# Six pairs of modulation quanta: channel tiles scaled and added by GpSimd, rows added by TensorE with ones

## What was changed

For pairs 2 to 7 GpSimd multiplies each of the 8 channel tiles (128 partitions x 512 columns, both quanta of the pair) by the condition's value of each partition and adds the eight products. It does so once for the latent and once for the context condition (pairs 2 to 5), or for the latent alone (pairs 6 and 7). TensorE then adds over the partitions with a 128x32 tile of ones. The copy by ScalarE and the transposes work on 256 columns instead of 512, and VectorE's sum over groups becomes one addition of the bias. GpSimd issues the DMAs of these six pairs. The pairs' slots are now 6, 8, 12, 15, 18, 21, 23 and 25.

```diff
-ADA_SLOTS = list(range(6, 21, 2))
+ADA_SLOTS = [6, 8, 12, 15, 18, 21, 23, 25]
+ADA_LOAD = {8: 0, 12: 1}
+POOL_PAIRS = range(2, 8)
+LATENT_PAIRS = (6, 7)
...
@@ SyncE's loads
-                if r - 2 in ADA_OF_SLOT:
-                    for n in ada_pair(ADA_OF_SLOT[r - 2]):
+                if r in ADA_LOAD:
+                    for n in ada_pair(ADA_LOAD[r]):
                         load_ada(n)
...
@@ GpSimd
+            def load_pair(j):
+                if j == 2:
+                    pool.wait_ge(ada_summed, ADA_FIRST)
+                else:
+                    pool.wait_ge(proj_done, G1_OF[("ada", 1 if j == 3 else j - 2)] + 1)
...
+                for part in range(2):
+                    tiles = slice(4 * part, 4 * part + 4)
+                    pool.dma_start(pair_raw(j)[:, tiles, :], src[:, tiles, :]).then_inc(pair_in[part][j % 2], 16)
+            def scaled(dst, j, k, a):
+                return step(nc.gpsimd.tensor_scalar(dst, pair_raw(j)[:, k, :], cond[:, k, a:a + 1], 0.5, ALU.mult, ALU.mult))
+            def folded(raw_k):
+                for n in (4, 2, 1):
+                    pool.wait_ge(pool_step, steps[0])
+                    for k in range(n):
+                        last = nc.gpsimd.tensor_tensor(raw_k[:, k, :], raw_k[:, k, :], raw_k[:, n + k, :], ALU.add)
+                        if n > 1:
+                            step(last)
+                last.then_inc(pair_summed, 1)
+            pool.wait_ge(cond_set, 1)
+            load_pair(2)
+            pool.wait_ge(n_hi, 2 * KT)
+            pool.wait_ge(n_lo, 2 * KT)
+            for j in POOL_PAIRS:
+                for k in range(KT):
+                    if k % 4 == 0:
+                        pair_landed(j, k // 4)
+                    if k == 4 and j + 1 in POOL_PAIRS:
+                        load_pair(j + 1)
+                    if j in LATENT_PAIRS:
+                        scaled(pair_raw(j)[:, k, :], j, k, 0)
+                        continue
+                    if k > 1:
+                        pool.wait_ge(pool_step, added)
+                    product = scaled(pair_acc(j) if k == 0 else rs[:], j, k, 0)
+                    pool.wait_ge(pool_step, product)
+                    if k:
+                        added = step(nc.gpsimd.tensor_tensor(pair_acc(j), pair_acc(j), rs[:], ALU.add))
+                    scaled(pair_raw(j)[:, k, :], j, k, 1)
+                folded(pair_raw(j))
...
@@ ScalarE: ada_pair_evacuate
+                if j in POOL_PAIRS:
+                    nc.scalar.activation(pair_rows, bank(g)[:, 0:2 * P], ACT.Copy).then_inc(freed["act"], 1)
...
@@ VectorE: ada_pair_finish, and the order of its evacuations
+                if j in POOL_PAIRS:
+                    pair_terms(bank(g), q // 12, 2 * (q % 12)).then_inc(freed["dve"], 1)
...
-                    if L0_CHUNKS[s - 1][0] == "bz":
+                    if L0_CHUNKS[s - 1][0] in ("az", "bz"):
                         l0_evacuate(s - 1)
...
@@ TensorE: condition_pair
+                if j in POOL_PAIRS:
+                    pe.wait_ge(pair_summed, j - 1)
+                    for half in range(2):
+                        for a in range(2):
+                            c = 2 * half + a
+                            rows = pair_raw(j)[:, 0, :] if a or j in LATENT_PAIRS else pair_acc(j)
+                            last = nc.tensor.matmul(bank(g)[32 * c:32 * c + 32, 0:2 * P], ones[:, 0:32],
+                                                    rows[:, 2 * P * half:2 * P * half + 2 * P], start=True, stop=True)
+                    last.then_inc(proj_done, 1)
+                    return
...
@@ TensorE: condition_pair_turn
+                rows = pair_rows if j in POOL_PAIRS else tanh[:, 1, :]
+                for e in range(2 if j in POOL_PAIRS else 4):
+                    last = nc.tensor.transpose(bank(g)[:, P * e:P * e + P], rows[:, P * e:P * e + P], ident)
```

More of the change, by code:

```diff
@@ L175, with ada_slot, ada_use, ada_before @@
 ADA_QUANTUM = [4, 0, 5, 1, 6, 2, 7, 3] + list(range(ADA_FIRST, ADA_ALL))
-ADA_SLOTS = list(range(6, 21, 2))
+ADA_SLOTS = [6, 8, 12, 15, 18, 21, 23, 25]
 ADA_OF_SLOT = {s: j for j, s in enumerate(ADA_SLOTS)}
+ADA_LOAD = {8: 0, 12: 1}
+POOL_PAIRS = range(2, 8)
+LATENT_PAIRS = (6, 7)
+def ada_slot(n):
+    return n % 2 if n >= ADA_FIRST else n % NADA_RAW
+def ada_use(n):
+    return n // NADA_RAW + 1 if n < ADA_FIRST else (n - ADA_FIRST) // 2 + 3
+def ada_before(n):
+    return n - NADA_RAW if n < ADA_FIRST + 2 else n - 2
 def ada_pair(j):
@@ L544, in build_program @@
         ada_summed, ada_copied, ada_turned, ada_set = sem("ada_summed"), sem("ada_copied"), sem("ada_turned"), sem("ada_set")
+        pair_in = [[sem(f"pair_in{part}{ring}") for ring in range(2)] for part in range(2)]
+        pair_summed, pool_step = sem("pair_summed"), sem("pool_step")
         amod_set = sem("amod_set")
@@ L659, in ada_bank, with pair_raw, pair_acc @@
             return (sc[:, 1, :], ac[:, :])[n % 2]
+        pair_rings = [ada_raw[:, 2 * ring:2 * ring + 2, :, :].rearrange("p a k m -> p (a k m)")
+                      .rearrange("p (k m) -> p k m", k=KT) for ring in range(2)]
+        pair_rows = cond32[:].rearrange("p k m -> p (k m)")
+        def pair_raw(j):
+            return pair_rings[1 - j % 2]
+        def pair_acc(j):
+            return ntmp[:, 2 * (j % 2):2 * (j % 2) + 2, :].rearrange("p a n -> p (a n)")
         def sums_ready(n):
@@ L761, in load_ada @@
                 if n >= NADA_RAW:
-                    sp.wait_ge(*sums_ready(n - NADA_RAW))
+                    sp.wait_ge(*sums_ready(ada_before(n)))
                 q = ADA_QUANTUM[n]
@@ L767, in load_ada @@
                     tiles = slice(4 * half, 4 * half + 4)
-                    sp.dma_start(ada_raw[:, n % NADA_RAW, tiles, :], src[:, tiles, :])\
-                        .then_inc(ada_in[half][n % NADA_RAW], 16)
+                    sp.dma_start(ada_raw[:, ada_slot(n), tiles, :], src[:, tiles, :])\
+                        .then_inc(ada_in[half][ada_slot(n)], 16)
             for r in range(HELD):
@@ L813, in _, with step @@
             pool.memset(eps_ln[:], LN_EPS).then_inc(eps_set, 1)
+            steps = [0]
+            def step(ins):
+                steps[0] += 1
+                ins.then_inc(pool_step, 1)
+                return steps[0]
+            def load_pair(j):
[3 more added lines that the diff above has]
+                    pool.wait_ge(proj_done, G1_OF[("ada", 1 if j == 3 else j - 2)] + 1)
+                q = ADA_QUANTUM[ada_pair(j)[0]]
+                c0 = ADA_COLS * (q % 12)
+                src = t["ada_w"][q // 12].rearrange("(k p) m -> p k m", p=P)[:, :, c0:c0 + 2 * ADA_COLS]
+                for part in range(2):
+                    tiles = slice(4 * part, 4 * part + 4)
+                    pool.dma_start(pair_raw(j)[:, tiles, :], src[:, tiles, :]).then_inc(pair_in[part][j % 2], 16)
@@ new lines, in pair_landed @@
+            def pair_landed(j, part):
+                pool.wait_ge(pair_in[part][j % 2], 16 * (j // 2))
+            def scaled(dst, j, k, a):
[8 more added lines that the diff above has]
+                last.then_inc(pair_summed, 1)
@@ L887, in ada_pair_evacuate @@
                 act.wait_ge(*pair_turned(j - 1))
-                nc.scalar.activation(tanh[:, 1, :], bank(g), ACT.Copy).then_inc(freed["act"], 1)
+                if j in POOL_PAIRS:
+                    nc.scalar.activation(pair_rows, bank(g)[:, 0:2 * P], ACT.Copy).then_inc(freed["act"], 1)
+                else:
+                    nc.scalar.activation(tanh[:, 1, :], bank(g), ACT.Copy).then_inc(freed["act"], 1)
             def modulated_hi(pair, part):
@@ L1474, in ada_pair_finish, with pair_terms @@
                 proj_ready(dve, g, None)
-                ada_terms(bank(g), q // 12, 2 * (q % 12), 4).then_inc(freed["dve"], 1)
+                if j in POOL_PAIRS:
+                    pair_terms(bank(g), q // 12, 2 * (q % 12)).then_inc(freed["dve"], 1)
+                else:
+                    ada_terms(bank(g), q // 12, 2 * (q % 12), 4).then_inc(freed["dve"], 1)
+            def pair_terms(turned, layer, m0):
+                col = V_ADAB + NADA * layer + m0
+                bias = vec[:, col:col + 4].rearrange("p (h e a) -> p h e a", h=2, a=1).broadcast_to([P, 2, 2, 2])
+                parts = turned[:, 0:2 * P].rearrange("p (e h a q) -> p h e a q", e=2, h=2, a=2)[:, :, :, :, 0]
+                dst = mod[:, layer, m0:m0 + 4, :].rearrange("p (h e) a -> p h e a", h=2)
+                return nc.vector.tensor_tensor(dst, parts, bias, ALU.add)
             def ada_terms(turned, layer, m0, n):
@@ L1654, in _ @@
                         ada_pair_finish(ADA_OF_SLOT[s - 1])
-                    if L0_CHUNKS[s - 1][0] != "bz":
+                    if L0_CHUNKS[s - 1][0] not in ("az", "bz"):
                         l0_evacuate(s - 1)
@@ L2180, in condition_sums @@
                 for half in range(2):
-                    pe.wait_ge(ada_in[half][n % NADA_RAW], 16 * (n // NADA_RAW + 1))
```

(8 more changed lines are left out.)

## The computation

```python
def adaln_terms(cond, w_ada, b_ada):          # cond [.., 1024], w_ada [1024, 3072]
    m = jax.nn.silu(cond) @ w_ada + b_ada
    return jnp.split(m, 3, axis=-1)
...
    for li in range(DEPTH):                   # DEPTH = 2
        shift_l, scale_l, gate_l = adaln_terms(c, ada_w[li], ada_b[li])
        shift_c, scale_c, gate_c = adaln_terms(c_ctx, ada_w[li], ada_b[li])
        xl = rms_norm(h_lat, norm_w[li]) * (1.0 + scale_l[:, None, :]) + shift_l[:, None, :]
        xc = rms_norm(h_ctx, norm_w[li]) * (1.0 + scale_c) + shift_c
        ...
        h_lat = h_lat + gate_l[:, None, :] * out_l
        if need_ctx:                          # li < DEPTH - 1
            h_ctx = h_ctx + gate_c * out_c
```

## Baseline

| | |
|---|---|
| time, median of 3 | 1055.14 us (1054.93 to 1055.58) |
| span of the profiled execution | 1052.2 us (the time beside it is the median above, 1055.14 us) |
| TensorE matmul busy | 1032.1 us (98%) |
| VectorE busy | 733.7 us (70%) |
| ScalarE busy | 591.1 us (56%) |
| GpSimd busy | 2.6 us, 10 instructions |
| share of the chain that ended last | PE 90%, DVE 6%, ACT 2% |
| DMA | 165.38 MB, mean 157 GB/s |

### One profiled run, no edit

One profiled execution on the slowest core, in us unless ns is written; L12 is line 12 of the kernel. 1 busy time (PEld: TensorE's weight loads), 2 busy tenths in 40 slices (PEclk: granted clock), 3 DMA queues, 4 the chain that ended last, 5 costly groups with the idle time before them and its releaser, 6 DMA issues.

```text
span 1052.2 us, 17814 instructions
## 1 busy us (share of the span) xinstructions
PE 1032.1 (98%) x6745; PEld 879.4 (84%) x6745; DVE 733.7 (70%) x1569; ACT 591.1 (56%) x1188; POOL 2.6 (0%) x10
## 2 busy tenths in 40 slices
PE   6999999999999999999999999999999999999997
PEld 3677777788986779989898988889989898888886
DVE  4635576786687657797689775658797688665565
ACT  4534245553365556567667664446578767655444
POOL 0000000000000000000000000000000000000000
PEclk9999999999999999999999999999999999999999
DMA  9998661223333225565555556666455456555662
GB/s 328 274 345 264 183 197 41 81 61 100 100 101 91 61 61 151 137 179 141 141 141 160 160 161 193 188 188 182 132 160 161 128 147 166 155 168 179 184 218 81
DMA packets 203693, 165.38 MB, mean 157 GB/s; under 512 B 7117, under 2 KB 172729, under 8 KB 203609
## 3 DMA queue, kind: packets, MB, share of 16 engines
q1 hardware_dynamic: 203088, 163.28, 53.0%
q0 software_dynamic: 192, 0.66, 0.2%
q10 hardware_dynamic: 328, 0.32, 0.1%
HBM read 163.18 MB, written 1.05 MB: 156 GB/s over the span
## 4 chain that ended last, share of the span: by engine, by line
PE 90%; DVE 6%; ACT 2%; issue 1%; DMA 0%; ACTq 0%; DVEq 0%
PE pj L2088 24%; PE pj L2090 23%; PE pj L2089 23%; DVE w_lo L1341 2%; PE tr L2657 1%; PE pj L2183 1%; PE ac L2450 1%; PE tr L2316 1%; PE ac L2593 1%; PE sc L2436 1%; PE sc L2304 1%; PE ac L2330 1%; ACT w_hi L839 1%; PE sc L2439 1%; PE ac L2596 0%
## 5 line engine op out<-in xcount | busy, mean ns | idle before, releaser
L1341 DVE TENSOR_TENSOR w_lo<-raw,w_hi 128x1024 fp32r<-128x1024 f32 (+2 forms) x258 | 309.4, 1202 | 154.5 <-ACT w_hi L839 153.4
L839 ACT ACTIVATE w_hi<-raw 128x1024 fp32r<-128x1024 f32 (+2 forms) x258 | 267.6, 1040 | 97.4 <-PE pj L2090 90.2
L2088 PE MATMUL pj<-h_hi,w_hi 128*128 128x256 f32 (+1 forms) x960 | 297.1, 309 | 0.5 <-DVE m_lo L1747 0.2
L2090 PE MATMUL pj<-h_hi,w_lo 128*128 128x256 f32 (+1 forms) x960 | 290.5, 303 | 0.0
L2089 PE MATMUL pj<-h_lo,w_hi 128*128 128x256 f32 (+1 forms) x960 | 290.3, 302 | 0.0
L2088 PEld LDWEIGHTS pj<-h_hi,w_hi 128*128 128x128 f32 x960 | 183.2, 191 | 16.5 <-issue 8.4
L2090 PEld LDWEIGHTS pj<-h_hi,w_lo 128*128 128x128 f32 x960 | 183.2, 191 | 7.2
L2089 PEld LDWEIGHTS pj<-h_lo,w_hi 128*128 128x128 f32 x960 | 183.4, 191 | 6.3
L2088 PE MATMUL pj<-w_hi,h_hi 128*128 128x512 f32 x344 | 137.3, 399 | 0.4 <-DVE h_lo L1415 0.4
L2090 PE MATMUL pj<-w_hi,h_lo 128*128 128x512 f32 x344 | 134.2, 390 | 0.0
L2089 PE MATMUL pj<-w_lo,h_hi 128*128 128x512 f32 x344 | 134.2, 390 | 0.0
(11 more groups left out here) (376 smaller groups left out, 1479.6 us busy)
## 6 DMA issues: line engine op xcount, KB each, us to landing
raw<-in_w_in_dram SPq DMA_DIRECT2D x152, 512.0 KB, 3.8
ada_raw<-in_ada_w_dram SPq DMA_DIRECT2D x48, 512.0 KB, 8.4
raw<-in_even_w_in_dram SPq DMA_DIRECT2D x28, 512.0 KB, 7.0
raw<-in_w_branch_dram SPq DMA_DIRECT2D x24, 512.0 KB, 3.6
raw<-in_w_out_dram SPq DMA_DIRECT2D x16, 512.0 KB, 4.3
raw<-in_odd_w_in_dram SPq DMA_DIRECT2D x11, 512.0 KB, 4.0
raw<-in_even_w_out_dram SPq DMA_DIRECT2D x8, 512.0 KB, 3.8
raw<-in_odd_w_out_dram SPq DMA_DIRECT2D x8, 512.0 KB, 3.9
```

Source lines behind the costliest of these rows:

```text
L839: last = nc.scalar.activation(hi, src, ACT.Copy)
L1341: last = nc.vector.tensor_tensor(lo, src, hi.bitcast(F32), ALU.subtract)
L2088: nc.tensor.matmul(dst, lh, rh, start=first, stop=False)
L2090: return nc.tensor.matmul(dst, ll, rh, start=False, stop=final)
```

## Timing with the edit

The kernel now needs 4.4% more time.

The changed kernel takes 1101.12 us (median of 4, 1099.71 to 1102.5) against 1055.04 us for the kernel before on the same chip (1054.59 to 1055.58): ratio 1.0438, 95% interval 1.0425 to 1.045. It is slower by 46 us, outside the range of the prediction.

A forecast was written before the change was run, and what follows sets the result against it. TensorE was taken to bound the kernel between about 60 and 220 us. Its 9 us less work gave 1055.1 - 9 = 1046, and 2 us of waiting for GpSimd made it 1048 us, range 1041 to 1067.

The forecast's parts named there:

- TensorE bounds the kernel here, and 9 us of its work go: Between about 60 and 220 us: fewer matmul passes and narrower transposes save TensorE 1.5 us a pair, 9 us in all.
- GpSimd a little late, 2 us in all: In the three slots between pairs: GpSimd needs 18.2 of 24.7 us at VectorE's prices; TensorE waits 2 us in all.
- GpSimd and VectorE hold each other up: Four full pairs: GpSimd at 30 us a pair costs about 20 us of waiting, giving 1066; chance of slower 0.34.

## Afterwards

### Why the prediction was wrong

**The main cause.** GpSimd's arithmetic costs the kernel 50 us: with it the changed kernel takes 1101.1 us, and with the arithmetic left out but for one addition a pair 1050.8 us. It costs in two ways, of about 30 and 20 us in the order in which the runs took them away. First, GpSimd is late: a full pair takes it 35.8 us where three slots take 24.7 us, and it idles 21.25 us before its first full result; TensorE waits 26.0 us for it, in three waits of 7.2, 11.2 and 7.7 us. Second, GpSimd's reads of SBUF hold up VectorE, which feeds the attention in these slots: with half of the work in the four full pairs, so that TensorE never waits for GpSimd, the kernel still took 1071.2 us, and with GpSimd about as busy but only writing it took 1050.1 us. The two are not independent: the same meeting of reads also lengthens GpSimd's own operations, and by the estimate below most of its lateness comes from that.

**Step by step, the 46 us.** Without the arithmetic the change gains 4 us (1050.8 against 1054.7 us). One condition instead of two brings 20.4 us back, all through VectorE (1071.2 us). The second condition costs 15.0 us with the load of pair 3 put behind the sums of pair 2 (1086.2 us); 11.4 us of waits for GpSimd come with it. The load in the middle of pair 2 costs the last 14.9 us (1101.1 us). The split into 30 and 20 us goes by these steps; the second condition's 15.0 us may hold some more of VectorE's delay. The trace splits the difference to the kernel without arithmetic in another way: TensorE's idle time grew by 36.4 us (26.0 waiting for GpSimd, 8.8 for VectorE's probabilities, most of the rest for ScalarE's exponentials) and its busy time by 11.5 us (1037.4 against 1025.9 us) though it does the same work.

**"TensorE bounds the kernel here, and 9 us of its work go": right in the parts, not in the sum.** Two of the terms can be read in the kernel without the arithmetic: the sums of a pair take 0.64 us in place of 1.93, the transposes 0.38 in place of 0.60, so 1.5 us a pair and 9 us for six. But only 4 us arrived at the end when nothing else was in the way. TensorE's busy time fell by 6.2 us, and 3.1 us of waits came up in slot 6, the first slot with such a pair, where pair 0's columns now land later: GpSimd's first load of 2 MB goes out at 43 us, ahead of pair 0's, which SyncE issues from 55.0 us on instead of 52.1 us (that the one delays the other was not tried apart). Behind these waits the granted clock was 0.91 between 62 and 80 us, where it had been 1.00, which cost about 1.6 us more. The sum had no term for either; with both, 9 becomes 4.3 us.

**"GpSimd a little late, 2 us in all": this is the step that failed.** The bound was taken from VectorE's 0.48 and 0.75 us, which gives 18.2 us a pair against 24.7 us between two pairs, and a factor of 1.36 was called in hand although nothing in the trace priced the engine. A full pair took 35.8 us, and TensorE waited 26.0 us. At the least, GpSimd takes 0.69 us for a scaling and 1.26 us for an addition of 512 columns. Sixteen and fourteen of these are 28.7 us, already more than the 24.7 us that were there. On average they took 0.96 and 1.43 us beside VectorE, which makes 35.4 us. The Trainium skill, "GPSIMD Engine Reference", section "Elementwise — side-by-side cycle accounting", gives 1.96 as the ratio to VectorE for an addition of 2048 columns. Here VectorE's addition of 512 columns takes 0.69 us in the kernel before, so the ratio is 1.26 to 0.69, 1.8.

The engine's own price would not have made it as late as that. GpSimd starts its first pair at 49.8 us, and with the arithmetic left out TensorE reaches the four full pairs at 108.2, 130.8, 154.5 and 183.2 us. By an estimate from these times, with GpSimd's idle 21.25 us and 28.7 us a pair, one pair comes 3 us late; with 35.8 us a pair the same working gives about 31 us of waiting, and 26.0 were measured. No run had GpSimd at 28.7 us a pair.

**A chain of loads that the sum left out.** GpSimd issues the load of the next pair in the middle of a pair. For pair 3 that load has to wait until TensorE has read the buffer for pair 1's sums in slot 8, and GpSimd stands still with it for 21.25 us, with half of pair 2's work undone. The diff shows the wait, and in the kernel before slot 8's sums began at 77.2 us, long after the 50 us at which GpSimd starts. Moving that one load behind pair 2's sums gave back 14.9 us.

**"GpSimd and VectorE hold each other up", named as the strongest way to the other side: the mechanism is right, its size and its place were not.** It was priced as GpSimd getting later (30 us a pair, 1066 us in all, where 35.8 us and 1101 us came), and its victim on the other side was to be VectorE's subtraction that makes w_lo, the low part of the weights. That one did grow, from 1.22 to 1.65 us on average between 50 and 260 us, but TensorE's matmuls never waited for w_lo in these slots. They waited for the attention's probabilities, which VectorE makes among these subtractions, and whose instructions grew from 0.75 to 1.43 us and from 0.49 to 1.05 us at 512 columns. The Trainium skill, "SBUF — State Buffer", section "Who interferes with whom", states that a VectorE instruction with two SBUF inputs contends with a GpSimd instruction that reads SBUF and not with one that only writes. The runs agree: with GpSimd writing only, the two-input instruction takes 0.75 us again and the kernel loses its 20.4 us of delay. The same section has VectorE contend with GpSimd, without this exception, where it runs in a 2-port mode, which a scaling can enter. VectorE's scaling stayed at 0.61 against 0.49 us, which fits; no view names the mode.

**The same disturbance costs more in the changed kernel, and why is open.** 150 GpSimd operations that nobody waits for cost the kernel before 7.1 us; 90 of them cost the changed kernel's slots about 12 us. A smaller time in hand is not shown to be the reason: between 110 and 219 us VectorE has 76.3 us of work in the kernel before and, by an estimate, about 79 us in the changed one when the instructions that GpSimd holds up are counted at their usual length. Nor is it settled why the real operations cost 20.4 us and the idle ones 12. They read two different tiles and take longer, but this was not tried apart.

**The clock.** No term stood for it. After a wait of 11.18 us TensorE's projections started every 0.43 us instead of every 0.23 us, at a granted clock of 0.50, the lower of its two levels. The mean granted clock of the whole run is 0.981 against 0.998. TensorE's busy time grew by 11.5 us against the kernel without GpSimd's arithmetic, for the same instructions. In the kernel before with idle GpSimd work added, where no wait for VectorE is longer than 1.5 us, the granted clock is 0.998.

### What to carry to other kernels

Before work goes to an idle engine, price it by that engine's own rows, or treat its price as unknown and give the other side the larger chance; and set it against the times at which its results are wanted, the lead before the first one included, not against the engine's idle time. GpSimd is not idle capacity beside a VectorE that reads two operands: both got longer here, 28.7 to 35.8 us for a pair of GpSimd's and 0.75 to 1.43 us for an instruction of VectorE's. What such a disturbance costs is measured with idle work in the changed kernel, not in the one before. A load that is issued in the middle of a job must have its buffer free by then, or it belongs behind the job.

### What the runs showed of the hardware that was not expected

- GpSimd's reads against VectorE, at 512 columns: VectorE's operation with two inputs 0.75 us alone, 1.43 us on average beside GpSimd; GpSimd's addition 1.26 us at the least, 2.26 us at the most.
- Fills by GpSimd (680 and 1340 columns, 0.68 and 1.24 us, 85 us in all) left the kernel's time unchanged: 1050.12 against 1050.81 us without them.
- One GpSimd addition of 1.3 us, with a DMA issue just before it, is enough to show: the instruction of VectorE's that met them took 2.25 us instead of 0.43.
- An addition on GpSimd that reads the same tile twice took 1.04 us at the least, one of two tiles 1.26 us.
- A DMA of 1 MB issued by GpSimd took 0.79 us of its time, twelve of them 9.4 us.
